# Mixer B's mean subtraction moved from VectorE to GpSimd

**Trace summary.** One profiled execution on the slowest core, in us unless ns is written; L12 is line 12 of the kernel. 1 busy time (PEld: TensorE's weight loads), 2 busy tenths in 40 slices (PEclk: granted clock), 3 DMA queues, 4 the chain that ended last, 5 costly groups with the idle time before them and its releaser, 6 DMA issues.

```text
span 778.8 us, 12265 instructions; the slowest of 8 cores (769.1 to 778.8 us)
## 1 busy us (share of the span) xinstructions
PE 696.2 (89%) x4080; PEld 327.8 (42%) x4080; DVE 435.2 (56%) x729; ACT 324.9 (42%) x526; POOL 59.0 (8%) x114
## 2 busy tenths in 40 slices
PE   2799999799999999896488999987799999999992
PEld 0244444344444444344134444532445454545550
DVE  1534135785579753467253313466745888953667
ACT  4523234344653324753443234422545453323462
POOL 0020000101111110010000000000010201110000
PEclk9989999989999999998699999998899999999997
DMA  8948662526364665259855574236060806274206
GB/s 176 208 74 161 134 129 53 94 50 107 56 107 62 115 155 87 44 85 212 229 121 102 104 142 84 54 55 157 6 108 15 144 7 113 52 149 68 43 1 243
DMA packets 39085, 79.88 MB, mean 103 GB/s; under 512 B 5072, under 2 KB 19024, under 8 KB 38992
## 3 DMA queue, kind: packets, MB, share of 16 engines
q0 software_dynamic: 15840, 45.72, 35.5%
q1 hardware_dynamic: 22128, 31.28, 15.3%
q10 hardware_dynamic: 1056, 2.10, 0.7%
HBM read 103.56 MB, written 11.08 MB: 147 GB/s over the span
## 4 chain that ended last, share of the span: by engine, by line
PE 67%; DMA 11%; DVE 11%; issue 5%; ACT 4%; SPq 1%; DVEq 1%; ACTq 0%; POOLq 0%
PE bank L685 14%; PE bank L705 13%; PE bank L726 12%; PE bank L630 7%; PE bank L656 6%; PE bank L646 4%; PE bank L699 3%; DMA y_p<-big 3%; PE bank L715 3%; DMA big<-xp 3%; DMA X<-glu 2%; PE bank L742 2%; DMA X<-glus 2%; DVE big L968 2%; PE bank L605 1%
## 5 line engine op out<-in xcount | busy, mean ns | idle before, releaser
L685 PE MATMUL bank<-ycat,ring 128*128 128x512 bf16 x512 | 117.4, 390 | 10.0 <-DVE ycat L913 6.5
L705 PE MATMUL bank<-hbf,ring 128*128 128x512 bf16 x512 | 120.9, 379 | 0.0
L656 PE MATMUL bank<-hbf,ring 128*128 128x512 bf16 x512 | 114.0, 382 | 2.2 <-DVE dts L1046 1.9
L726 PE MATMUL bank<-hbf,ring 128*128 128x512 bf16 x384 | 84.5, 379 | 0.0
L1170 POOL DMA_DIRECT2D ring<-wts x76 | 40.7, 538 | 574.4 <-PE bank L656 143.7
L685 PEld LDWEIGHTS bank<-ycat,ring 128*128 128x128 bf16 x512 | 51.0, 100 | 74.5 <-issue 18.7
L656 PEld LDWEIGHTS bank<-hbf,ring 128*128 128x128 bf16 x512 | 49.5, 98 | 65.1 <-issue 8.1
L1061 DVE SCALAR_TENSOR_TENSOR dts<-et,bank 128x512 f32<-128x512 f32 x68 | 46.6, 685 | 52.5 <-ACT et L865 37.0
L705 PEld LDWEIGHTS bank<-hbf,ring 128*128 128x128 bf16 x512 | 49.9, 98 | 59.3 <-issue 0.2
L928 DVE TENSOR_TENSOR big<-bank,big 128x512 f32<-128x512 f32 x64 | 42.6, 687 | 42.9 <-PE bank L685 42.9
L630 PE MATMUL bank<-hbf,ring 128*128 128x512 bf16 x288 | 66.2, 390 | 0.0
(11 more groups left out here) (145 smaller groups left out, 751.0 us busy)
## 6 DMA issues: line engine op xcount, KB each, us to landing
ring<-wts POOLq DMA_DIRECT2D x76, 512.0 KB, 6.5
X<-glu SPq DMA_DIRECT2D x64, 135.0 KB, 4.9
big<-xp SPq DMA_DIRECT2D x6, 1024.0 KB, 10.3
y_p<-big SPq DMA_DIRECT2D x8, 512.0 KB, 5.7
small<-wts POOLq DMA_DIRECT2D x24, 128.0 KB, 6.6
X<-glus SPq DMA_DIRECT2D x16, 152.0 KB, 5.0
pT<-pp POOLq DMA_DIRECT2D x8, 256.0 KB, 8.2
big<-xp SPq DMA_DIRECT2D x4, 512.0 KB, 10.0
```

The lines of the kernel that those rows point to most:

```text
L656: ins = pe.matmul(out, lhsT=wv[n // 2][:, k, col:col + 128], rhs=b.hbf[:, k, 0:T], start=(k == 0), stop=(k == 7))
L685: ins = pe.matmul(out, lhsT=wv[c // 2][:, k, c0:c0 + 128], rhs=b.ycat[:, k, 0:T], start=(n == 0), stop=(n == 7))
L705: ins = pe.matmul(out, lhsT=wv[c // 2][:, k, c0:c0 + 128], rhs=b.hbf[:, k, 0:T], start=(k == 0), stop=(k == 7))
L726: ins = pe.matmul(out, lhsT=wv[c // 2][:, k, c0:c0 + 128], rhs=b.hbf[:, k, 0:T], start=(k == 0), stop=(k == 7))
```

**Old kernel.**

- time, median of 3 (lowest to highest): 781.95 us (779.86 to 850.06)
- profiled execution: time, span: 780.37 us, 778.8 us
- spans of the eight cores: 769.1 to 778.8 us
- TensorE busy: 696.2 us, 89%
- VectorE busy: 435.2 us, 56%
- ScalarE busy: 324.9 us, 42%
- GpSimd busy: 59.0 us, 8%
- mean granted TensorE clock, slowest core: 0.958

**Computes.**

```python
conv_b, nb_b = _causal_dwconv(buf_b[j], glu, conv_b_w[j])
conv_b = conv_b + conv_b_bias[j]
# _layernorm: y = (x - mu) * rsqrt(var + EPS) * g + b
y_b = silu(_layernorm(conv_b, ln_b_gamma[j], ln_b_beta[j])) * silu(b_z)
out = concatenate([y_a, y_b], axis=-1) @ w_out_even[j]
h = h + out
```

**Modification.** The subtraction of each Y item becomes a GpSimd instruction, in GpSimd's queue at the place of the item. It writes one of two buffers in X4[1], in turn, where it wrote a single one before. It waits for the last convolution of the phase, for the variance, and for the scaling two Y items earlier. VectorE's scaling reads those buffers. The copies of shifted rows wait, in phase 1, for the last Y item of phase 0.

```diff
+def pool_events(it, un):
+    st, u, i = it
+    return [("xc", (u, i))] if st == "Y" else []
 ...
     if st == "Y":
-        return [("xc", (u, i)), ("xn", (u, i))] + [("yb", (u, i))]
+        return [("xn", (u, i)), ("yb", (u, i))]
 ...
+    xcb = [X4[1].bitcast(F32)[:, 512 * n:512 * n + 512] for n in range(2)]
 ...
+        if st == "Y":
+            pool_plan.append(("xc", it))
 ...
             elif st == "Y":
                 n = y_no[it]
-                if n:
-                    w.wait_ge("xn", *y_key[n - 1])
-                w.wait_ge("var", u)
-                dve.tensor_tensor(out=dt_[0][:, 0:T], in0=b.xb[:, i, 0:T], in1=b.lnm[:, 0:T], op=ALU.subtract).then_inc(sm["xc"], 1)
                 w.wait_ge("rs", u)
                 w.wait_ge("xc", u, i)
                 if n >= 2:
                     w.wait_ge("sy", *y_key[n - 2])
-                dve.tensor_tensor(out=xnt[n % 2][:, 0:T], in0=dt_[0][:, 0:T], in1=b.lnr[:, 0:T], op=ALU.mult).then_inc(sm["xn"], 1)
+                dve.tensor_tensor(out=xnt[n % 2][:, 0:T], in0=xcb[n % 2][:, 0:T], in1=b.lnr[:, 0:T], op=ALU.mult).then_inc(sm["xn"], 1)
                 y_rest()
 ...
         elif d[0] == "x4":
+            if units[u].phase:
+                w.wait_ge("xn", 1, 3)
 ...
     def pool_program(pool):
         w = Waits(pool)
         for d in pool_plan:
-            issue(pool, w, d)
+            if d[0] == "xc":
+                it = d[1]
+                st, u, i = it
+                un, b, n = units[u], B[u], y_no[it]
+                w.wait_ge("mm", first_group[c_item[-1 if un.phase else 7]])
+                w.wait_ge("var", u)
+                if n >= 2:
+                    w.wait_ge("xn", *y_key[n - 2])
+                pool.tensor_tensor(out=xcb[n % 2][:, 0:un.T], in0=b.xb[:, i, 0:un.T], in1=b.lnm[:, 0:un.T], op=ALU.subtract).then_inc(sm["xc"], 1)
+            else:
+                issue(pool, w, d)
```

More of the change, by code:

```diff
@@ L378, in build @@
             count(kind, key)
+        for kind, key in pool_events(it, units[it[1]]):
+            count(kind, key)
     for g in range(ng):
@@ L491, in build @@
     dma_sem = {}
-    for q, queue in (("sp", sp_plan), ("pool", pool_plan), ("act", act_plan)):
+    for q, queue in (("sp", sp_plan), ("pool", [d for d in pool_plan if d[0] != "xc"]), ("act", act_plan)):
         for d in queue:
```

**Estimate beforehand.** TensorE was taken to bound the kernel but to wait for VectorE around the change. Of 9.3 us that can go, a quarter was taken off for GpSimd, leaving about 7 us gained: 775 us, range 769 to 783.

**After the run.** Run time went down by 0.54%.

The changed kernel takes 777.14 us (median of 11 runs) where the kernel before takes 781.95 us in its 11 runs. The ratio is 0.9946, with a 95% interval of 0.9928 to 0.9965: 4.2 us faster, between 2.7 and 5.6 us (781.95 times one less the ratio). Medians and ratios leave out or outvote a few runs in which one die had a lower clock.

The account below looks back on a forecast made before the run.

Parts of the forecast that it names:

- VectorE's chain decides in these stretches: Around the change TensorE waits for VectorE: 4.8 us in the first phase, 2.6 + 2.6 + 5.7 us in the second.
- the time falls by less than 2%: Whole kernel: a time within 2% of the one before was given 0.93, faster by over 2% 0.04.
- The gross sum: Mixer B's subtractions ahead of TensorE waits in both phases: 2.7 + 3.3 + 3.3 = 9.3 us can go.
- The first phase's wait: Late output projection rows, first phase: four subtractions of the first prompt tile stand in the chain, 4 x 0.68 = 2.7 us.
- in the second phase the waits: Subtractions ahead of two output projection waits, 3.3 us, and between them and the first residual add, 3.3 us.
- The allowance for GpSimd: A quarter off the 9.3 us, because a tile's last rows are subtracted on GpSimd while VectorE is busy.
- The rival of the forecast: VectorE stands still while GpSimd subtracts; the 9.3 us turn into a loss, time 791 us; chance 3 in 100.
- Its assumption on GpSimd's length: Within the rival: GpSimd needs twice VectorE's 0.68 us for each subtraction.
- weight loads behind subtractions would do no harm: GpSimd's queue: weight loads now stand behind subtractions, but their slots are read some microseconds later.

**Why the prediction was right in its range and wrong in two of its terms.**

The main cause: taking the subtraction off VectorE frees about 13.5 us, and GpSimd's subtraction, running beside VectorE, takes about 9.3 us of that back. With the subtraction left out on both engines the kernel had 0.9827 of the time before (0.9787 to 0.9867); with GpSimd's instruction cut to two columns, all waits kept, 0.9819 (0.9781 to 0.9856); with the whole subtraction made but its result unread 0.9943 (0.9919 to 0.9966), as with the change itself (0.9946, 0.9928 to 0.9965). The take-back is (0.9946 - 0.9827) x 782 us = 9.3 us, give or take some 3 us by these intervals. It falls on both phases: in medians over the eight cores, from mixer B's last statistics matmul to the first gate matmul behind the output projection, leaving the subtraction out gained 4.0 us in the first phase and 9.5 us in the second, the change 0.1 and 3.9 us.

That VectorE's chain decides in these stretches, and that the time falls by less than 2%, was right. The predicted 775 us lies near the measured 777.14 us, inside the range of 769 to 783 us. That it is so near is luck: two errors opposed each other.

The gross sum was too small. The forecast counted the subtractions in front of three waits of TensorE, for late rows of the output projection in either phase and for the first residual add of the second, 2.7 + 3.3 + 3.3 = 9.3 us; without any subtraction the kernel became 13.5 us shorter. The first phase's wait was well sized (2.8 us measured, 2.7 forecast); in the second phase the waits fell by 5.1 us (median of the cores) where 6.6 were forecast. The sum left out two things. The matmuls of mixer A, the layer's other half, among which the subtractions are woven, also waited for VectorE and ScalarE in the second phase, 3.8 us before and 1.6 without the subtraction (medians). And TensorE's clock: the same matmuls kept TensorE busy 1.2 us less in the first phase's stretch and 1.8 us less in the second's, at mean granted clocks of 0.97 and 0.96 instead of 0.95 and 0.92 (medians). With these two the terms come to 13.1 of the 13.5 us. In the first phase of the kernel before, a stretch of mostly idle TensorE is followed by six microseconds at a granted clock of 0.51 on the slowest core, about its lower level of 1.2 GHz, and 121 matmuls of the output projection took 28.99 us; without the subtraction they took 27.96 us on six of the eight cores, and 26.28 us on the two whose clock stayed at 1.00. The changed kernel gained nothing here: the clock fell as before, and the run took 28.69 us. The Trainium skill, "TensorE: Matmul & The Clock Gate", part 1 on the clock gate, says that the clock is set by how busy TensorE has been; the trace agrees, with 0.51 right behind the idle stretch.

The allowance for GpSimd, a quarter of the sum or 2.3 us, is the term that failed most: 9.3 us were taken back. It assumed that most rows are subtracted while VectorE idles, and that only the last rows of a tile meet a busy VectorE. GpSimd did find room ahead for the first row, but its queue puts weight loads in front of the second row, so that the second and third rows of the first tile ran back to back from 135.79 to 138.30 us, in the middle of mixer A's chain. There they held one VectorE copy of two columns for 2.48 us instead of 0.17. Together with 1.4 us lost on two gate products at 151.66 us that is 3.7 us, where 2.7 us had left the chain. Not all of it fell on TensorE's path: the first phase's wait still went from 4.8 to 4.5 us, 0.3 us instead of 2.7. In the second phase TensorE's three waits fell from 10.9 to 7.6 us on the slowest core, half of the 6.6 us forecast.

The rival of the forecast, that VectorE stands still while GpSimd subtracts, has the right mechanism at about twice its price. It was given 3 chances in 100 and turned the gain of 9.3 us into a loss of 9.3 us, a take-back of 18.6 us; measured are 9.3 us, since VectorE is held only where its instructions fall beside a subtraction. Its assumption on GpSimd's length was near: 1.26 us against 0.684, 1.84 times. The Trainium skill, "SBUF — State Buffer", section "SBUF: two separate sides", says that the port pair shared by VectorE and GpSimd is an exclusive lock, taken for a whole instruction. By that, a VectorE instruction begun in a subtraction's time is held at least to its end, and the trace agrees: the copy ended at 135.85 + 2.48 = 138.33 us, with the second of the two subtractions (138.30 us) and not between them. The same section says that VectorE operations with two SBUF inputs are held only by a GpSimd operation that reads SBUF, and this agrees too: with a memset in the subtraction's place, which only writes SBUF, they kept 0.68 to 0.69 us, and the kernel took 0.9803 of the time before.

That weight loads behind subtractions would do no harm was nearly right: against the start of their phase they were issued 1.9 us later in the second phase, and TensorE waited 0.3 us for one.

**What to carry to other kernels.**

That GpSimd is idle does not make work moved there from VectorE free: price each GpSimd instruction that reads SBUF by its own length against the VectorE instructions that fall beside it, and look for pauses of VectorE long enough to hold it. In a trace such holding shows in no wait row; compare the longest with the median duration of each VectorE line (here 2.48 us against 0.17). And where a wait of TensorE is cut, look at the granted clock behind it as well, since that can add to the gain: here about 3 of the 13.5 us that a free subtraction would have given.

**What the runs showed of the hardware.**

GpSimd's subtraction of 128x512 float32 took 1.26 us where nothing held it, 1.84 times VectorE's 0.684 us; the Trainium skill's "GPSIMD Engine Reference", section "Elementwise — side-by-side cycle accounting", has 1.96 times for an add four times as long, which agrees roughly. Holding goes both ways: two subtractions in a row took 2.51 us beside a copy that they held, and 3.25 us beside two gate products, which took 2.81 us instead of 1.4. A VectorE instruction can be held however little it moves: a copy of two columns lost 2.3 us. A VectorE product of one operand in PSUM and one in SBUF was not held. The timeline of the changed kernel shows it in the middle of two subtractions with its usual 0.69 us:

```profile
496.09 2.52 POOL L1270 TENSOR_TENSOR X<-big,lnm 128x512 f32<-128x512 f32 x2
...
497.71 0.69 DVE L1036 TENSOR_TENSOR cxe<-bank,qt 128x512 f32<-128x512 f32 x1 [3.50 <-ACT qt L864]
```
